# A two-layer float32 decoder trunk: the output product of attention starts on finished heads, norm factors are applied after the products, two memory products are split, and the last expert is written out

## What was changed

The query product and the dense mixer take transposes of the raw `h`. Half of `h` is transposed while the second half of the output product before it still runs, and the row factor `rstd` goes into the softmax's scale, into `Silu` and the gate product, or into the router's logits. The first half of the output product `o` gets banks 6 and 7 and encloses the last heads. In layer 1 the products `v` 0, `v` 1, `k` (0,0) and `k` (0,1) use split operands, and the order of the mixer there is changed. The loop makes seven turns; the eighth is written out behind the branch, loads nothing for a next one, takes the gate rows' transposes and the adding of returned rows (now on DVE) inside, and finishes its output one half of the columns at a time.

```diff
-                add([("k", l, n, i)], [(("c", "w_kv", l, BLK * n + 256 * i), False, None)])
+                add([("k", l, n, i)], [(("c", "w_kv", l, BLK * n + 256 * i), item in MEM_SPLIT[l], "dve")])
...
-       [("us",), ("v", 0), ("inj", 0), ("inj", 1), ("v", 1), ("k", 0, 0), ("k", 0, 1), ("gt", 0), ("y",), ("k", 1, 0), ("k", 1, 1), ("yT",),
-        ("gt", 1), ("mean",), ("gt", 2), ("var",), ("gt", 3), ("rs",), ("zg", 0), ("ln",), ("za", 0), ("zg", 1), ("za", 1),
+       [("us",), ("v", 0), ("v", 1), ("k", 0, 0), ("k", 0, 1), ("inj", 0), ("inj", 1), ("gt", 0), ("gt", 1), ("y",),
+        ("k", 1, 0), ("k", 1, 1),
+        ("gt", 2), ("yT",), ("gt", 3), ("mean",), ("zg", 0), ("var",), ("za", 0), ("rs",), ("zg", 1), ("ln",), ("za", 1),
...
+MEM_SPLIT = ((), (("v", 0), ("v", 1), ("k", 0, 0), ("k", 0, 1)))
...
+INSIDE_O = {(0, 4): (("pT", 2), ("oT", 1), ("pT", 3), ("oT", 2)), (1, 0): (("oT", 3),)}
...
+        def bank_of(name):
+            return ps[:, 6 + name[3], :] if name[0] == "o" and name[2] == 0 else bank(AT[name])
...
+                need(h_ready, TT)
+                for i in range(i0, i0 + 2):
+                    o = begin((kind, l, i))
+                    for j in range(2):
+                        for t in range(TT):
+                            ins = pe.transpose(o[:, j * T + t * P:j * T + (t + 1) * P],
+                                               h[:, t, (2 * i + j) * P:(2 * i + j + 1) * P], ident[:, :])
...
+                for hh in range(2):
+                    os.append(begin(("q", l, hh)))
+                    ws.append(next_chunk())
+                    half(hh, 0, range(4))
+                    if hh == 0:
+                        raw_columns("hT2", l, 2)
+                for hh in range(2):
+                    half(hh, 0, range(4, KD))
+                    end(half(hh, 1, range(KD)))
...
-                transposes([("hT2", l, i) for i in range(4)], hn, hn_ready)
...
-                    token_major([("o", l, n, t) for t in range(TT)], a_hi, a_lo, KD, fresh=a_lo_ready if n == 0 else None)
-                transposes([("hT3", l, i) for i in range(4)], hn, hn_ready)
+                    token_major([("o", l, n, t) for t in range(TT)], x_hi, x_lo, KD, fresh=a_lo_ready if n == 0 else None,
+                                between={at: attend_all(items) for at, items in INSIDE_O.items()} if n == 0
+                                else {(0, 4): lambda: raw_columns("hT3", l, 0)})
...
+            with pe.Fori(0, NE - 1) as e:
                 expert(e)
             with pe.If(most > P):
                 with pe.Fori(0, NE) as e:
-                    expert(e + NE)
...
+                    expert(e + (NE - 1))
+                last_expert(2 * NE - 1)
+            with pe.Else():
+                last_expert(NE - 1)
...
+                if l == 1:
+                    nc.scalar.activation(flat(mem_hi), flat(memT), ACT.Copy).then_inc(mem_hi_ready, 1)
...
-                                                 scale=1.0 / math.sqrt(HD), bias=snb[:, hh, t:t + 1],
+                                                 scale=rs16[:, t:t + 1], bias=snb[:, hh, t:t + 1],
...
-            link(V.tensor_tensor(lg[:, :, :], o[:, 0:TT * NE].rearrange("p (t n) -> p t n", t=TT), both(rb), ALU.add))
+            for t in range(TT):
+                link(V.scalar_tensor_tensor(lg[:, t, :], o[:, t * NE:(t + 1) * NE], rstd[:, t:t + 1], rb, ALU.mult, ALU.add))
```

More of the change, by code:

```diff
@@ L803, in _ @@
             with sp.If(most > P):
-                all_experts(NE)
-                sp.wait_ge(e_loaded[SPLITS - 1], 2 * NE * (32 * EC // RAW_E) + 32)
+                expert_at_end(NE - 1, True)
+                experts_but_one(NE)
+                expert_at_end(2 * NE - 1, False)
             with sp.Else():
[L807 to L811, removed]
+                expert_at_end(NE - 1, False)
+            for k, (t, w) in enumerate(OUT_PIECES):
+                sp.wait_ge(out_ready, k + 1)
+                sp.dma_start(out[0, t * P:(t + 1) * P, w], hn[:, t, w]).then_inc(out_stored, 16)
+            sp.wait_ge(out_stored, 16 * len(OUT_PIECES))
         @block.tensor
@@ L865, in token_major @@
                         kk = 4 * c + k
-                        if between is not None and (c, i) == (0, 4):
-                            between()
+                        if between is not None and (c, i) in between:
+                            between[c, i]()
                         if fresh and t == 0 and kk % every == 0:
@@ L910, in transposes, with raw_columns, first_queries, half @@
                             end(ins)
+            def raw_columns(kind, l, i0):
+                need(h_ready, TT)
[5 more added lines that the diff above has]
+                                               h[:, t, (2 * i + j) * P:(2 * i + j + 1) * P], ident[:, :])
+                    end(ins)
+            def first_queries(l):
+                os, ws = [], []
+                def half(hh, j, ks):
+                    o, (w_h, w_l, _) = os[hh], ws[hh]
+                    for k in ks:
+                        w = slice(k * 256 + j * P, k * 256 + (j + 1) * P)
+                        if (hh, j) == (0, 0) and k % 2 == 0:
+                            need(x_lo_ready, 1)
+                        ins = three(o[:, j * T:(j + 1) * T], a_hi[:, k, :], a_lo[:, k, :], w_h[:, w], w_l[:, w],
+                                    k == 0, k == KD - 1, weights_move=False)
+                    return ins
+                for hh in range(2):
[7 more added lines that the diff above has]
+                    end(half(hh, 1, range(KD)))
             def merged_columns(l, i0):
@@ L1197, in _, with expert @@
             most = pe.value_load(over[0:1, 0:1], min_val=0, max_val=T)
-            def expert(it):
+            def expert(it, last=False):
                 at = [0]
@@ L1252, in expert @@
                                 ins.then_inc(part_done, 1)
-                        if r == len(RUNS) - 1:
+                        if r == len(RUNS) - 1 and not last:
                             columns(0)
@@ L1266, in expert @@
                             if piece == 1 and f == 8:
-                                columns(1)
+                                if last:
+                                    gate_rows(it)
+                                else:
+                                    columns(1)
+                            if last and piece == 1 and f == 2 * (hi - lo) - 2:
+                                last_products(os, f, loaded(), loaded())
+                                break
                             w_h, w_l, done = loaded()
@@ L1276, in expert, with last_products, gate_rows, last_expert @@
                                 ins.then_inc(part_done, 1)
-            with pe.Fori(0, NE) as e:
+            def last_products(os, f0, *parts):
+                for n in range(2):
+                    w = slice(n * BLK, (n + 1) * BLK)
+                    for f, (w_h, w_l, done) in enumerate(parts):
+                        ins = three(os[n], e_hi[:, f0 + f, :], e_lo[:, f0 + f, :], w_h[:, w], w_l[:, w], False, f == 1)
+                        if f == 0 and n == 1:
+                            ins.then_inc(part_done, 1)
+                    ins.then_inc(mm_done, 1)
+            def gate_rows(it):
+                pe.wait_ge(gated_ready, 1)
+                pe.wait_ge(ga_read, it * 2 + 2)
+                for t in range(TT):
+                    ins = pe.transpose(ps[:, 6, t * P:(t + 1) * P], pickg[:, t, :], ident[:, :])
+                ins.then_inc(gT_done, 1)
+            def last_expert(it):
+                expert(it, last=True)
+                pe.wait_ge(gT_ready, 1)
+                for n in range(2):
+                    pe.wait_ge(ye_ready, it * 4 + (n + 4))
+                    for t in range(TT):
+                        i = len(PLAN) + 2 * n + t
+                        pe.wait_ge(bank_free[i % RING_BANKS], (it + 1) * (len(RAT) // RING_BANKS) + i // RING_BANKS)
+                        pe.matmul(bank(i), gT[:, t, :], ye[:, n * BLK:(n + 1) * BLK], start=True,
+                                  stop=True).then_inc(last_done, 1)
+            with pe.Fori(0, NE - 1) as e:
                 expert(e)
@@ L1343, in h_sums, with x_high @@
                                          accum_out=ssq[:, t, n_:n_ + 1]).then_inc(ssq_ready, 1)
[L1345 to L1348 removed]
+            def x_high(kind, l, row, to=x_hi, parts=range(4), ahead=True):
+                for i in parts:
+                    o = result((kind, l, i), ahead=ahead and (l, row) != (0, ROW_MIX))
                     for j in range(2):
                         k = 2 * i + j
[L1351 removed]
+                        dst, src = to[:, k, :], o[:, j * T:(j + 1) * T]
                         if row == ROW_MIX:
@@ L1507, in _ @@
                                          scale=0.25).then_inc(x_hi_ready, 2)
-                split.upto(("out", l, 1, 1))
-                h_sums()
-                x_high("hT2", l, ROW_X)
```

(87 more changed lines are left out.)

217 lines of the change are left out of this document (116 added, 101 removed).

## The computation

```python
def rmsnorm(x, g):
    return x * rsqrt(mean(x * x, axis=-1) + 1e-6) * g

def cross_attention(hn, mem_n, w_q, w_kv, w_o):          # 4 heads of 256
    q = (hn @ w_q).reshape(bsz, s, 4, 256)
    k, v = split(mem_n @ w_kv, 2, axis=-1)               # by heads
    scores = einsum("bshd,bmhd->bhsm", q, k) / sqrt(256)
    p = softmax(scores, axis=-1)
    return einsum("bhsm,bmhd->bshd", p, v).reshape(bsz, s, 1024) @ w_o

h, mem_n = x, rmsnorm(mem, mem_norm_g)
for i in range(2):
    proj = rmsnorm(h, norm_mix_g[i]) @ w_in[i]           # 1024 x 3584
    h = h + (sigmoid(g_A) * conv_branch + sigmoid(g_B) * ssm_branch) @ w_out[i]
    h = h + cross_attention(rmsnorm(h, norm_xattn_g[i]), mem_n, w_q[i], w_kv[i], w_o[i])
    hn = rmsnorm(h, norm_ffn_g[i])
    if i == 0:
        h = h + (silu(hn @ w_gate) * (hn @ w_up)) @ w_down            # width 2816
    else:                                                # logits = hn @ router_w + router_b
        h = h + sum over the top 2 of 8: gate_e * swiglu_e(hn)        # width 3584
out = rmsnorm(h, final_norm_g)
```

## Where the time went without the edit

| what | value |
|---|---|
| median of three runs | 1888.06 us |
| profiled execution, its own time | 1890.25 us |
| its span in the profile | 1888.4 us |
| PE busy | 1784.5 us, 94% |
| VectorE (DVE) busy | 1509.9 us, 80% |
| ScalarE (ACT) busy | 1135.8 us, 60% |
| granted TensorE clock, mean | 0.977 of full speed |

### Its profile

The page is one execution under the profiler, slowest core; times in us unless marked ns, Lnnn a source line. Parts: engine busy times, 40 slices in busy tenths (PEclk is TensorE's granted clock), DMA queues, the critical chain, the costliest instruction groups (busy, mean ns, idle before and its releaser), DMA issues.

```text
span 1888.4 us, 26004 instructions
## 1 busy us (share of the span) xinstructions
PE 1784.5 (94%) x8515; PEld 1476.9 (78%) x8515; DVE 1509.9 (80%) x1825; ACT 1135.8 (60%) x1296; POOL 112.8 (6%) x173
## 2 busy tenths in 40 slices
PE   6899878899998999898899999999999999999997
PEld 6587768788888688687788888888888888888875
DVE  5769675576776776754798989989899898998997
ACT  5234344444444024443588888888888888888875
POOL 4000001100000000011000000000000000000340
PEclk9999999999998999999899999999999999999998
DMA  7364535366854455454799999999999999999994
GB/s 231 117 214 168 178 112 166 119 228 225 290 187 162 140 201 201 134 179 156 269 393 381 381 389 350 408 371 382 397 349 405 365 389 397 347 406 374 383 373 157
DMA packets 193808, 522.88 MB, mean 277 GB/s; under 512 B 9384, under 2 KB 56888, under 8 KB 192456
## 3 DMA queue, kind: packets, MB, share of 16 engines
q1 hardware_dynamic: 185456, 494.96, 71.3%
q0 software_dynamic: 7280, 25.73, 3.8%
q10 hardware_dynamic: 1000, 1.27, 0.3%
HBM read 495.19 MB, written 26.74 MB: 276 GB/s over the span
## 4 chain that ended last, share of the span: by engine, by line
PE 80%; DVE 11%; issue 3%; ACT 3%; DMA 2%; POOL 0%; ACTq 0%; DVEq 0%; POOLq 0%; SPq 0%
PE ps L836 21%; PE ps L838 21%; PE ps L837 21%; PE ps L874 3%; DVE w_lo L709 3%; PE ps L894 2%; DVE w_lo L730 2%; DMA ring<-in_w_in 1%; PE ps L839 1%; PE ps L1221 1%; DVE arena L589 1%; PE ps L840 1%; PE ps L841 1%; ACT w_hi L706 1%; PE ps L1037 1%
## 5 line engine op out<-in xcount | busy, mean ns | idle before, releaser
L836 PE MATMUL ps<-w_hi,x_hi 128*128 128x512 f32 x1296 | 513.8, 396 | 21.8 <-DVE w_lo L709 7.5
L837 PE MATMUL ps<-w_lo,x_hi 128*128 128x512 f32 x1296 | 508.4, 392 | 0.0
L838 PE MATMUL ps<-w_hi,x_lo 128*128 128x512 f32 x1296 | 508.1, 392 | 0.0
L730 DVE TENSOR_TENSOR w_lo<-ring,w_hi 128x1024 fp32r<-128x1024 f32 x292 | 339.9, 1225 | 13.7 <-ACT w_hi L727 6.4
L709 DVE TENSOR_TENSOR w_lo<-ring,w_hi 128x2048 fp32r<-128x2048 f32 x97 | 221.5, 2290 | 114.6 <-ACT w_hi L706 110.8
L836 PEld LDWEIGHTS ps<-w_hi,x_hi 128*128 128x128 f32 x1296 | 245.6, 189 | 77.8 <-issue 12.0
L727 ACT ACTIVATE w_hi<-ring 128x1024 fp32r<-128x1024 f32 x288 | 286.2, 1055 | 20.0 <-PE ps L838 19.4
L706 ACT ACTIVATE w_hi<-ring 128x2048 fp32r<-128x2048 f32 x97 | 185.2, 1916 | 184.2 <-PE ps L838 110.7
L836 PE MATMUL ps<-w_hi,a_hi 128*128 128x512 f32 x696 | 276.9, 398 | 12.7 <-DVE a_lo L2007 5.1
L838 PEld LDWEIGHTS ps<-w_hi,x_lo 128*128 128x128 f32 x1296 | 245.6, 189 | 52.0
L837 PEld LDWEIGHTS ps<-w_lo,x_hi 128*128 128x128 f32 x1296 | 245.7, 190 | 49.7
(11 more groups left out here) (323 smaller groups left out, 1908.9 us busy)
## 6 DMA issues: line engine op xcount, KB each, us to landing
ring<-in_moe_w_gate_up SPq DMA_DIRECT2D x107, 1024.0 KB
trigT<-in_moe_w_gate_up SPq DMA_DIRECT2D x64, 1024.0 KB
ring<-in_moe_w_down SPq DMA_DIRECT2D x40, 1024.0 KB
v<-in_moe_w_gate_up SPq DMA_DIRECT2D x32, 1024.0 KB
trigT<-in_moe_w_down SPq DMA_DIRECT2D x32, 1024.0 KB
ring<-in_w_in SPq DMA_DIRECT2D x28, 1024.0 KB
memT<-in_moe_w_gate_up SPq DMA_DIRECT2D x24, 1024.0 KB
memT<-in_moe_w_down SPq DMA_DIRECT2D x24, 1024.0 KB
```

The source lines that it names most:

```text
L730: self.eng.tensor_tensor(lo, src, hi.bitcast(F32), ALU.subtract).then_inc(low_done[self.who], 1)
L836: pe.matmul(o, hi, w_h, start=start, stop=False)
L837: pe.matmul(o, hi, w_l, start=False, stop=False)
L838: return pe.matmul(o, lo, w_h, start=False, stop=stop)
```

## On the chip

Faster: a run takes 2.2% less time than it did.

The kernel after takes 1847.56 us (median of four runs, 1846.43 to 1847.96) against 1888.12 us before: 40.6 us less, a ratio of 0.9779 with a 95% interval of 0.9762 to 0.9796. The forecast was 31 us less; the time lies at the fast edge of the range, and the ratio puts it just outside.

The account below looks back on a forecast made before the run. The prediction took PE to bound the kernel nearly everywhere (94% busy). Its terms, 18.5 + 3 + 7 + 3 = 31.5 us, taken from 1888 gave 1856.5 us; it predicted 1857 us, 1847 to 1870 in 8 of 10 cases.

Parts of the forecast that it names:

- each of three boundaries: Sub-layer boundaries where PE stands while the norm is made: hiding most of it gains 4.5 us each, clock included.
- the router: Between the last attention and the experts, where PE stands 10.3 of 32 us: a gain of 5 us.
- the chain behind the logits: At the router: this chain stays, with 5 us still put on the router.
- Output passes between the last softmaxes: In the attentions: output passes fill perhaps 1.5 us of PE's standing in each layer, 3 us in all.
- The memory products: Mixer of layer 1: splitting both v and two k products gains 7 us; VectorE pays with six more chunk splits.
- the order, valued at zero: The new order of the mixer of layer 1, counted as no gain or loss.
- the last expert: Behind the last expert: earlier gate rows, rows added ahead and first half columns finished first gain 4 us, less 1 us.
- leaving the loop a turn earlier: At the loop's exit before the written-out expert: a loss of 1 us.
- The strongest way to a slower end: VectorE bounds layer 1's mixer (PE waits some 15 us), last expert awaits instructions about 25 us: about 1897 us; slower 0.03.

## Afterwards

### Why the time fell by 40 us and not by 31

Main cause: PE no longer waits for the norm at the sub-layer boundaries. The four stages around the two attentions, from each output product of a mixer to the scores and from there into the next sub-layer, take 26.1 us less (237.8 to 211.7 us): 17.5 us of PE's idle time, 11.3 of them waits for the normalised rows `hn`, and 8.6 us of its busy time, 7.1 of them in the three stages whose granted clock rose from 0.96 or 0.97 to 1.00. 3.6 us of this are given back behind the router. With all transposes put back behind the output products, and the norm factor still applied late, 19.2 of the 26.1 us remained, no wait for `hn` came back, and the kernel took 1857.1 us (1847.6 with the whole change). That the late factor alone gives the 19.2 us is not shown, for no run applied it early again.

The boundaries and the attentions: the forecast put 4.5 us on each of three boundaries, 5 us on the router and 3 us on the attentions, 21.5 us in all, and 22.5 came (26.1 less 3.6). The mechanism was as argued at the three boundaries: squares, `rstd` and `hn` left the path, and the granted clock ahead of the dense mixer is 1.00 instead of 0.76. That the sum fits is in part luck, for two misses cancel. Each query boundary gave more (6.4 and 5.9 us for 4.5): 4.4 and 3.7 us of idle time, and 2.0 and 2.2 us of passes, as the granted clock of these stages rose from 0.97 to 1.00. The router gave less: 5 us were put on it, and its stage and the way to the gathering together gave 2.2 us with the attention's share in it. Between the last attention and the experts PE stands 10.9 of 32 us, as it did before (10.3), so no standstill was saved in that stretch. The forecast said that the chain behind the logits stays. It grew: GpSimd's gain multiplication moved onto it and held VectorE up for 2.6 us. That the one caused the other is read from the traces, where VectorE's choice of experts ends within 0.05 us of GpSimd's work; no run moved the multiplication.

Output passes between the last softmaxes were put at 3 us and are worth 2.2: with all heads ahead of the output product both attention stages took 1.1 us more.

The memory products and the new order of the mixer of layer 1: 7 us were forecast and 7.5 came. The size was right and one of its reasons was not. The passes save 8.0 us, near the 7 reckoned (33.3 us instead of 41.3), but the order, valued at zero, is not neutral: with whole operands in the new order the stage took 191.1 us, 6.7 more than in the old order with the same operands. What the order is worth with split operands was not measured apart.

The step that failed is the last expert, the term "4 us, less 1 us for leaving the loop a turn earlier". It is 10.3 us: with this part alone in the kernel before, the stage of the experts fell from 980.8 to 971.1 us, and with the whole change to 970.5. The forecast looked only behind the last expert and put nothing on the time inside it. The 10.3 us are made up so:

- Inside the eighth expert, where nothing was forecast, 5.4 us (125.3 to 120.0). In the kernel before, GpSimd scaled and added the returned rows for 29 us of it, and VectorE's splits in that time took up to 2.2 us in the mean of a group instead of 1.22, so that PE waited 4.1 us for the low parts of weights that VectorE makes in these splits. With the rows given back to GpSimd in the new kernel, such waits were 6.3 us, the eighth expert took 128.3 us, and the whole stage took 6.0 us more. 1.3 us of the 5.4 stay open.
- Behind its last pass, where 4 us were forecast, 7.4 us (20.0 to 12.6): 5.77 us of wait became 1.12, and the final products take 3.67 us for 5.61.
- The seven experts ahead and the exit from the loop, where a loss of 1 us was forecast, lose 2.5 us (835.4 to 838.0), with 3.4 us of standstill at the exit.

The strongest way to a slower end, VectorE bounding the mixer of layer 1 and the last expert waiting for instructions, did not come. In that mixer PE stands 5.9 us with the whole change and 5.2 before; it lost 3.4 us at the exit from the loop, and no run shows 25.

On the wait for VectorE, the Trainium skill says in "SBUF — State Buffer", section "SBUF: two separate sides", that a VectorE instruction with two SBUF inputs and a GpSimd one that reads SBUF exclude each other for the whole instruction. By that rule a split that meets GpSimd at work waits for that instruction's end. For GpSimd's additions the trace of the kernel with the rows given back to it agrees: a split begun 0.31 us after an addition of 2.66 us ended 3.43 us after its own start, while the end of the addition plus the 1.22 us of an undisturbed split makes 3.57. For its scalings, which read SBUF too, the recorded spans do not agree: of the three splits that began within a scaling of 4.65 us, one took 2.05 us and two took 1.21. On the loop, the Trainium skill says in "Runtime: NRT & Kernel Launch", section "Instruction fetch mechanics", that a taken branch to code outside the fetched window stalls the engine; the trace agrees as far as it goes, 3.40 us at the exit, with no wait shown and two transfers of instructions begun in it.

### What to carry to other kernels

A row factor need not be applied before a product: apply it where the product is taken out, transpose the raw rows, and prepare half of them during the product before. Then look at where the displaced small work lands, for here it landed on the router. Before costing a tail, compare the mean of VectorE's main group in windows with and without GpSimd at work; a group that is slower there is a term of the sum. And test a reordering together with what makes room for it: here it came with split operands, and the two gained 7.5 us; without them it cost 6.7.

### What the runs showed of the hardware that was not expected

- VectorE's subtraction of two SBUF operands took 1.22 us for 128x1024 elements with GpSimd at rest, and 1.87 to 1.97 us in the mean while GpSimd scaled and added rows. Single ones took 3.4 us beside an addition on GpSimd, and 1.21 or 2.05 us beside a scaling.
- A subtraction of 128x2 took 2.18 instead of 0.14 us beside a GpSimd multiplication, and in another trace a cast of 128x16 took 3.04 instead of 0.17 us.
- Leaving the loop for straight code cost PE 2.3 to 3.4 us at the exit itself, in seven traces, with nothing shown that it waited for; in five of them 0.2 to 1.7 us more of the same kind followed within 7 us.
- A product of 256 tokens by 1024 by 512 takes 13.7 us with whole float32 operands, and 10.9 us as three passes of split ones.
